# Three groups of 128x128 transposes moved from TensorE to DMA in a hybrid attention and scan layer

## The edit

Three groups of transposes as DMA transfers.

The normalised rows (128 transfers of 128x256), B (32 of 128x512) and the attended rows (32 of 128x512) are transposed by a DMA with `transpose=True` on the SP queue, from SBUF to SBUF. The matmuls with the identity and the copies out of PSUM go. The stores to `mixs` come one step (one block of queries) later than the transposes. `yn` and `ysm` get a third buffer. `openb` keeps a PSUM bank that is being filled from being given out again.

```diff
     def nextP():
         pbank[0] += 1
+        if pbank[0] % 2 == openb[0]:
+            pbank[0] += 1
         return pbank[0] % 2
...
     def gen_vz(hp):
         for t in range(16):
-            bk = nextP()
+            bk = openb[0] = nextP()
...
+            openb[0] = None
             vz_evac(bk, hp, t)
...
             def tr_B():
-                bk = nextA()
-                bv = banks[bk].bitcast(BF16)
-                for cc in range(4):
-                    TR(bv[:, cc * 128:(cc + 1) * 128], BT[par][:, cc * 128:(cc + 1) * 128], ident_bf[:, :],
-                       [b_BT[par], b_const], [bkb[bk]], signal=(cc == 3))
-                CPY("act", B_tok[par][:, :, :].rearrange("p a b -> p (a b)"), bv[:, 0:512], [bkb[bk]], [b_Btok[par]])
-                yield 0.3
+                p.dma("sp", [(B_tok[par][:, :, :], BT[par][:, :])], "btr%d" % par, reads=[b_BT[par]],
+                      writes=[b_Btok[par]], transpose=True)
...
-            yield from tr_B()
             yield from conv_tok(0)
+            tr_B()
             yield from conv_tok(1)
...
         def post_tr(n):
+            i3 = n % 3
+            p.dma("sp", [(ysm[i3][:, :, :], yn_bf[i3][:, :])], "ytr%d" % i3, reads=[b_yn[i3]], writes=[b_ysm[i3]],
+                  transpose=True)
+
+        def post_st(n):
             g, c, par, cq, i2 = idx(n)
-            xbv = banks[4].bitcast(BF16)
-            for j in range(2):
-                TR(xbv[:, j * 128:(j + 1) * 128], yn_bf[i2][:, j * 128:(j + 1) * 128], ident_bf[:, :],
-                   [b_yn[i2], b_const], [bkb[4]], signal=(j == 1))
-            CPY("act" if n % 2 else "dve", ysm[i2][:, :, :].rearrange("p a b -> p (a b)"), xbv[:, 0:256],
-                [bkb[4]], [b_ysm[i2]])
+            i3 = n % 3
             bm = Buf("mix")
-            mix_toks.append(p.dma("sp", [(mixs[c, :, 8 + 2 * g:10 + 2 * g, :], ysm[i2][:, :, :])],
-                                  "ysm%d" % i2, reads=[b_ysm[i2]], writes=[bm]))
+            mix_toks.append(p.dma("sp", [(mixs[c, :, 8 + 2 * g:10 + 2 * g, :], ysm[i3][:, :, :])],
+                                  "ysm%d" % i3, reads=[b_ysm[i3]], writes=[bm]))
             b_mix[c].append(bm)
...
         def O_tr(h, g):
             s = g % 2
-            bk = nextP()
             a3 = (4 * h + g) % 3
-            bv = banks[bk].bitcast(BF16)
-            for qb in range(4):
-                TR(bv[:, qb * 128:(qb + 1) * 128], atg[s][:, qb, :], ident_bf[:, :], [b_atg[s], b_const], [bkb[bk]],
-                   signal=(qb == 3))
-            CPY("act", attst[a3][:, :], bv[:, 0:512], [bkb[bk]], [b_att[a3]])
+            p.dma("sp", [(attst[a3][:, :].rearrange("p (a b) -> p a b", a=4),
+                          atg[s][:, :, :].rearrange("p a b -> p (a b)"))], "attr%d" % a3, reads=[b_atg[s]],
+                  writes=[b_att[a3]], transpose=True)
+            stq.append((h, g))
+            if len(stq) > 1:
+                O_st(*stq.pop(0))
+
+        def O_st(h, g):
+            a3 = (4 * h + g) % 3
             bm = Buf("mix")
...
-        for n in range(128 + LAG + 1):
+        for n in range(128 + LAG + 2):
...
-            if n > LAG:
+            if LAG < n < 128 + LAG + 1:
                 post_tr(n - LAG - 1)
+            if n > LAG + 1:
+                post_st(n - LAG - 2)
```

More of the change, by code:

```diff
@@ L438, in build_program @@
     pbank = [0]
+    openb = [None]
     def nextP():
         pbank[0] += 1
+        if pbank[0] % 2 == openb[0]:
+            pbank[0] += 1
         return pbank[0] % 2
@@ L762, in build_program @@
         ysm = [RD1.alloc([128, 2, 128], BF16, "ysm%d" % i) for i in range(2)]
+        yn_bf.append(RA.alloc([128, 256], BF16, "yn2"))
+        ysm.append(RA.alloc([128, 2, 128], BF16, "ysm2"))
         w_ex = RD2.alloc([128, 8, D], BF16, "w_ex")
@@ L784, in build_program @@
         b_t2 = bufs("t2", 2); b_uf = bufs("uf", 6); b_carry = Buf("carry"); b_prev = Buf("prev")
-        b_yn = bufs("yn", 2); b_ysm = bufs("ysm", 2); b_ss = bufs("ss", 8); b_rstd = bufs("rstd", 8); b_nrw = Buf("nrw")
+        b_yn = bufs("yn", 3); b_ysm = bufs("ysm", 3); b_ss = bufs("ss", 8); b_rstd = bufs("rstd", 8); b_nrw = Buf("nrw")
         b_junk = Buf("junk")
@@ L853, in proj @@
                 slab, bs = slabs[k % 4], b_slab[k % 4]
-                bk = nextA()
+                bk = openb[0] = nextA()
                 for kc in range(16):
@@ L1018, in post_yn @@
             i8 = n % 8
-            STT("dve", yn_bf[i2][:, :], uf[n % 6][:, :], rstd[:, i8:i8 + 1], normw[g % 2][:, :], ALU.mult, ALU.mult,
-                [b_uf[n % 6], b_rstd[i8], b_normw[g % 2]], [b_yn[i2]])
+            i3 = n % 3
+            STT("dve", yn_bf[i3][:, :], uf[n % 6][:, :], rstd[:, i8:i8 + 1], normw[g % 2][:, :], ALU.mult, ALU.mult,
+                [b_uf[n % 6], b_rstd[i8], b_normw[g % 2]], [b_yn[i3]])
         def post_tr(n):
+            i3 = n % 3
+            p.dma("sp", [(ysm[i3][:, :, :], yn_bf[i3][:, :])], "ytr%d" % i3, reads=[b_yn[i3]], writes=[b_ysm[i3]],
+                  transpose=True)
+        def post_st(n):
             g, c, par, cq, i2 = idx(n)
-            xbv = banks[4].bitcast(BF16)
-            for j in range(2):
-                TR(xbv[:, j * 128:(j + 1) * 128], yn_bf[i2][:, j * 128:(j + 1) * 128], ident_bf[:, :],
-                   [b_yn[i2], b_const], [bkb[4]], signal=(j == 1))
-            CPY("act" if n % 2 else "dve", ysm[i2][:, :, :].rearrange("p a b -> p (a b)"), xbv[:, 0:256],
-                [bkb[4]], [b_ysm[i2]])
+            i3 = n % 3
             bm = Buf("mix")
-            mix_toks.append(p.dma("sp", [(mixs[c, :, 8 + 2 * g:10 + 2 * g, :], ysm[i2][:, :, :])],
-                                  "ysm%d" % i2, reads=[b_ysm[i2]], writes=[bm]))
+            mix_toks.append(p.dma("sp", [(mixs[c, :, 8 + 2 * g:10 + 2 * g, :], ysm[i3][:, :, :])],
+                                  "ysm%d" % i3, reads=[b_ysm[i3]], writes=[bm]))
             b_mix[c].append(bm)
@@ L1241, in O_tr @@
                 b_mix[t].append(bm)
+        stq = []
         gen = None
```

## What the kernel has to compute

```python
def hybrid_mixer(x, w_in, b_forget, conv_w, conv_b, dt_bias, a_log, d_skip, ssd_norm_w, w_out):
    proj = x @ w_in                                              # (b, l, 10280)
    q, k, v, f_logit, z_att, z_ssd, xbc, dt_raw = jnp.split(proj, _split_points(PROJ_SIZES), axis=-1)
    log_f = jax.nn.log_sigmoid(f_logit + b_forget)
    att = fox_attention(q, k, v, log_f)                          # 8 heads x 128, causal
    att = att * jax.nn.silu(z_att)
    xbc = jax.nn.silu(causal_depthwise_conv(xbc, conv_w, conv_b))
    xs, Bm, Cm = jnp.split(xbc, [D_SSD, D_SSD + SSD_GROUPS * D_STATE], axis=-1)
    dt = jax.nn.softplus(dt_raw + dt_bias)
    y = ssd_chunked(xs, dt, -jnp.exp(a_log), Bm, Cm)             # 8 groups, chunks of 128 tokens
    y = y + d_skip[:, None] * xs
    y = gated_group_rmsnorm(y, z_ssd, ssd_norm_w)
    mixed = jnp.concatenate([att, y], axis=-1)                   # (b, l, 3072)
    return mixed @ w_out

x = layer_norm(alpha * x + hybrid_mixer(x, ...), ln_g, ln_b)
```

## The kernel as it stood

| | |
|---|---|
| median of 3 runs | 1987.95 us |
| the profiled execution | 1988.22 us |
| its span, slowest core | 1986.7 us (cores: 1970.5 to 1986.7) |
| TensorE busy | 1867.1 us (94%) |
| VectorE, ScalarE, GpSimd busy | 998.4, 777.5, 546.7 us |
| granted TensorE clock, mean by core | 0.985 to 0.99 |
| transfers of the SP queue | 108.82 MB, 19.0% of the 16 engines' time |

### Its profile

The page is one execution under the profiler, slowest core; times in us unless marked ns, Lnnn a source line. Parts: engine busy times, 40 slices in busy tenths (PEclk is TensorE's granted clock), DMA queues, the critical chain, the costliest instruction groups (busy, mean ns, idle before and its releaser), DMA issues.

```text
span 1986.7 us, 35920 instructions; the slowest of 8 cores (1970.5 to 1986.7 us)
## 1 busy us (share of the span) xinstructions
PE 1867.1 (94%) x12310; PEld 1044.2 (53%) x12310; DVE 998.4 (50%) x2241; ACT 777.5 (39%) x1914; POOL 546.7 (28%) x730
## 2 busy tenths in 40 slices
PE   6997899999999888999999999999999997999997
PEld 2444444445444454666666666666666563444443
DVE  0033222222222334767677676767666665556555
ACT  1222433443444564555555555555545551000000
POOL 3000000000000004555555555655555550000000
PEclk9998999999999998999999999999999998999998
DMA  9909043441801501342525242432544446444431
GB/s 149 132 6 140 12 72 54 67 70 38 114 6 30 107 12 41 69 98 61 116 62 112 61 93 66 89 90 56 115 145 85 130 126 219 157 135 138 154 122 59
DMA packets 93444, 179.32 MB, mean 90 GB/s; under 512 B 25096, under 2 KB 51880, under 8 KB 86448
## 3 DMA queue, kind: packets, MB, share of 16 engines
q0 software_dynamic: 19392, 68.20, 21.5%
q1 hardware_dynamic: 73872, 108.82, 19.0%
HBM read 215.27 MB, written 42.22 MB: 130 GB/s over the span
## 4 chain that ended last, share of the span: by engine, by line
PE 85%; DMA 5%; ACT 4%; DVE 3%; issue 3%; SPq 0%; POOL 0%; DVEq 0%; ACTq 0%; POOLq 0%
PE bank L338 83%; DMA vz_slab<-wpack 2%; PE bank L341 2%; ACT P L350 1%; ACT tt L350 1%; DMA abc_r<-acs_d 1%; DVE MT_r L354 1%; DMA w_out_bf<-wob 1%; DVE xt L364 1%; ACT vp L369 1%; DMA mixs<-ysm_r 1%; SPq L111 0%; DMA lnb<-cpack 0%; DVE gz L364 0%; DVE atg L364 0%
## 5 line engine op out<-in xcount | busy, mean ns | idle before, releaser
L338 PE MATMUL bank<-xT_bf,slab 128*128 128x512 bf16 x2048 | 483.6, 382 | 20.1 <-DMA xT_bf<-xT 18.1
L338 PEld LDWEIGHTS bank<-xT_bf,slab 128*128 128x128 bf16 x2048 | 195.7, 98 | 234.4 <-issue 30.7
L338 PE MATMUL bank<-vz_slab,xT_bf 128*128 128x512 bf16 x1024 | 247.5, 385 | 22.9 <-DVE gz L364 13.3
L338 PE MATMUL bank<-w_out_bf,mb 128*128 128x512 bf16 x1024 | 236.4, 384 | 0.0
L338 PE MATMUL bank<-xT_bf,slab_r 128*128 128x512 bf16 x1024 | 235.7, 380 | 0.0
L350 ACT ACTIVATE dec_r<-abc_r,nb_tok 128x128 bf16<-128x128 f32 x512 | 205.0, 400 | 36.9 <-ACT dec_r L350 1.9
L350 ACT ACTIVATE tt<-bank 128x512 f32<-128x512 f32 (+1 forms) x256 | 139.1, 543 | 143.0 <-PE bank L338 135.8
L354 POOL TENSOR_TENSOR t_r<-t_r,xd_r 128x256 f32<-128x256 f32 x120 | 99.8, 831 | 342.1 <-DVE t_r L354 335.1
L338 PEld LDWEIGHTS bank<-vz_slab,xT_bf 128*128 128x128 bf16 x1024 | 98.4, 99 | 132.5 <-issue 33.8
L338 PEld LDWEIGHTS bank<-w_out_bf,mb 128*128 128x128 bf16 x1024 | 100.9, 99 | 121.8 <-issue 5.2
L354 POOL TENSOR_TENSOR abc_r<-abc_r,mask 128x512 f32<-128x512 f32 x128 | 148.9, 1163 | 22.6 <-DMA abc_r<-acs_d 22.0
(11 more groups left out here) (146 smaller groups left out, 2704.4 us busy)
## 6 DMA issues: line engine op xcount, KB each, us to landing
abc_r<-acs_d SPq DMA_DIRECT2D x128, 256.0 KB, 3.5
slab<-wpack POOLq DMA_DIRECT2D x20, 1024.0 KB, 10.9
xt<-x_tok SPq DMA_DIRECT2D x16, 1024.0 KB, 6.6
out<-xt SPq DMA_DIRECT2D x64, 256.0 KB, 2.5
wob<-w_out POOLq DMA_DIRECT2D x24, 512.0 KB, 25.6
slab_r<-wpack POOLq DMA_DIRECT2D x12, 1024.0 KB, 10.7
mb<-mixs SPq DMA_DIRECT2D x16, 768.0 KB, 5.3
xT_bf<-xT POOLq DMA_DIRECT2D x16, 512.0 KB, 44.8
```

What stands on the lines that cost most here:

```text
L338: return p.op("pe", lambda e: e.matmul(outap, lhsT, rhs, start=start, stop=stop), reads, writes, signal)
```

## A guess before measuring

TensorE was taken to bound the kernel where the change acts; 29 us of transposes and 12 us of attention waits sum to 41 us, giving 1947 us, expected between 1922 and 2010.

## Timing with the edit

Faster: a run takes 2.8% less time than it did.

The changed kernel takes 1931.72 us (median of 4 runs, 1929.88 to 1933.39). Its ratio to the kernel before is 0.9717, 95% interval [0.9694, 0.9741]: 2.8% faster, 56 us. Some executions come out several per cent longer, with a lower granted clock on the cores of one die; every time here is the median of the others. The profiled execution has a span of 1931.8 us on its slowest core (cores: 1916.5 to 1931.8), at mean granted clocks of 0.984 to 0.989, as before the change.

The account below looks back on a forecast made before the run.

Parts of the forecast that it names:

- What bounds the kernel: TensorE bounds where the change acts: busy 571 of 580 us in the steady scan, 484 of 530 us in attention.
- Array time: On TensorE, 512 transposes removed at 57 ns each save 29 us, with nothing put in their place there.
- The waits of attention: TensorE's waits in attention for atg, gz and P, 34 us together, were to shrink by 12 us.
- the wait for `atg`: In attention, TensorE's 4.8 us wait for atg before the transposes of attended rows was to vanish.
- the order of the two projection banks: In attention, the 7.4 us gz wait shrinks: no transpose takes the other bank and sends the next unit back.
- the ScalarE copy ahead of an exponential: In attention, the 22.2 us wait for P shrinks a little, without a 512-column copy between two exponentials.
- SP should seldom stand waiting: On the SP queue, three small transposing transfers fit into a 6.9 us scan step; stores come a step later.
- the forecast's rival: Each transposing transfer holds SP 6 us; scan steps take 8 us, time near 2088 us; slower by over 2%: 0.20.

## Review

### Why the prediction was right, and what it mis-sized

**What bounds the kernel: right.** The forecast said that TensorE bounds both stages and that work taken off it comes off the time. The kernel went from 1987.95 to 1931.72 us, and with each part put back its stages alone returned to within 1.2 us of the length that they had before.

**The main cause.** With the transposes of the attended rows put back on TensorE alone, attention went from 549.7 to 579.9 us (580.8 before the change) and the kernel to 1966.3 us. With those of yn and B put back alone, the scan went from 870.5 to 889.2 us, the last stage from 327.3 to 336.7 us, and the kernel to 1960.5 us. So by the medians of the cores about 31 us of the 56 come from the attended rows, and about 26 us from yn and B. On the slowest cores it is 27.0 us in attention and 32.5 us in scan and last stage, less 4.6 us that they lose at the start and between the stages. By the times of the kernels the two parts give 34.6 and 28.8 us, more than the 56 in sum: with the attended rows put back, the slowest core also waited 9.2 us for a transposed B.

**Array time: near, and a little short.** The forecast took 55 to 60 ns for one transpose from the distance to the next matmul, and not the listed 219 ns: 29 us for 512. TensorE's busy time fell by 38 us. In the scan, 384 at 57 ns are 22 us; scan and last stage together became 26.2 us shorter, 68 ns for each. What makes the other 4 us was not tested. The Trainium skill, "TensorE: Matmul & The Clock Gate", Part 4: PE-mode transpose, gives about 390 ns for a 128x128 transpose in isolation and 275 ns in a kernel. The trace doesn't agree for a stream of matmuls: 219 ns listed, 55 to 60 ns until the next one starts.

**The waits of attention: the term that was mis-sized.** The sum was 41 us, and 56 came: 12 of the 15 us between them are attention. The forecast put 12 us on the waits of TensorE that would go, and 19 us on attention with its 7 us of array time; it was 31 us. Named rightly were the three causes: the wait for `atg`, the order of the two projection banks (seen as the wait for gz) and the ScalarE copy ahead of an exponential (the wait for P). Too small was the size. The forecast read the waits from 250 us on. There the wait for gz is 7.4 us; over the whole of attention it is 13.3 us, and it fell by 9.8 us on the quicker cores. With P and the smaller waits TensorE waited 18.3 us less there. The wait for `atg` was smaller than it looked: 3.3 of its 4.8 us lie behind attention, where the changed kernel waits for the scan's first tile instead, and that stretch became 1.4 us longer.

Each cause, added alone to the changed kernel, lengthens attention: the spoilt order of the two projection banks by 19.3 us, the matmuls with their wait for `atg` by 16.8 us, the ScalarE copy by 12.8 us. All three together cost 30.2 us, not 48.9. One reason shows in the waits: with the order spoilt alone TensorE waits 21.9 us for a projection bank on core 1, with all three 15.2 us: there the transposes stand between two projections, and the bank is emptied meanwhile. Another is that the kernels with matmuls or copy added still transpose by DMA, and VectorE makes `atg` late there. So the shares of the three can't be told from these runs: the bank order is worth 9.0 us taken away from the three and 19.3 us added alone, matmuls and copy together 10.9 and 21.2 us. The bank order is neither work nor transfer: a third user of a pair of alternating PSUM banks turned the next projection back to the bank just filled.

**"SP should seldom stand waiting": right for the steady scan, wrong in attention and at the scan's end.** A transposing transfer of normalised rows held SP for about 1.16 us in the median and landed in 3.2 us, so the forecast's rival, 6 us of the queue for each, did not come about: with a store at 0.52, a load of `abc` at 0.32 and a quarter of B's transpose a step takes SP some 2.3 us of 6.8. TensorE waited 0 to 1.6 us in all, by core, for a transposed B.

In attention, single transfers of attended rows held SP for up to 11.7 us. VectorE then waits for the `atg` buffer that such a transfer has yet to read, which it never did before the change. In the changed kernel, on the slowest core (us in total, times, longest):

```profile
DVE atg L364 <- DMA attst<-atg: 14.5, 3, 6.1
```

One transfer held SP for 11.5 us from 497.6 us on; VectorE waited 6.0 us and began the next `atg` at 517.4 us, the gate behind it came late, and TensorE stood 3.3 us. The four cores with attention of 550.4 to 554.3 us are those where the longest such hold is 11.0 us or more; on the four with 548.5 to 549.0 us it is at most 8.5 us. Why SP was held so long is not shown, and a third buffer of `atg` was not tried.

At the end of the scan SP issues the loads of the last stage ahead of the transposes. SP's timeline of the changed kernel (start, duration of the issue):

```profile
1572.29 14.50 SPq L111 DMA_DIRECT2D w_out_bf<-wob  x4
1586.84 0.42 SPq L111 DMA_DIRECT2D xt<-x_tok  x1
1587.31 0.43 SPq L111 DMA_DIRECT2D lng<-cpack  x1
1587.78 0.43 SPq L111 DMA_DIRECT2D mb<-mixs  x1
1588.25 0.66 SPq L111 DMA_DIRECT2D xt<-x_tok  x1
1589.06 1.17 SPq L111 DMA_TRANSPOSE ysm_r<-yn_r  x1
```

VectorE's timeline there, and then TensorE's:

```profile
1588.96 0.42 DVE L354 TENSOR_TENSOR t_r<-t_r,bank 128x256 f32<-128x256 f32 x1
1600.17 0.48 DVE L364 SCALAR_TENSOR_TENSOR yn_r<-uf_r,rstd_r,normw_r 128x256 bf16<-128x256 f32 x1 [10.79 <-DMA ysm_r<-yn_r]
...
1603.55 0.41 DVE L354 TENSOR_TENSOR MT_r<-dec_r,cb_bf_r 128x512 bf16<-128x512 bf16 x1
```

```profile
1604.11 0.37 PE L338 MATMUL bank<-xs_tok_r,MT_r 128*128 128x64 bf16 x4 [10.40 <-DVE MT_r L354]
```

The transpose issued at 1589.06 us, behind loads of 512 to 1024 KB, lands 11.0 us later in the chain of work. VectorE waits 10.8 us for the `yn` buffer that it reads, makes MT late (a tile of the scan that TensorE reads), and TensorE stands 10.4 us. As much was lost there before, in another form: 2.9 us for MT, and 7.4 us for `ysm` in bank 4 after the scan's last step. So the wait moved from the last stage into the scan, and most of the 8.2 us by which the last stage became shorter is this: scan and last stage have to be taken together. That another buffer of `yn` or a later load would save these 10 us was not tried.

### What to carry to other kernels

Before moving a small step off the bounding engine, list what else it takes there: the turn of a shared PSUM bank, a copy ahead of another engine's critical instruction, a wait in the engine's order. Here the matmuls' own array time in attention was, by the estimate, 7 us of 31. Read the waits over the whole stage: the window from 250 us on showed 7.4 of 13.3 us. Price a part both ways, added alone and taken away from the whole, and don't add up the single prices: the bank order gave 19.3 and 9.0 us. After such a move, look at where the new queue meets its large transfers and at the buffers that a transfer holds: the steady scan showed nothing, while in attention VectorE waited 14.5 us for buffers on the slowest core.

### What the runs showed of the hardware

In the median a transposing transfer held SP's queue for nearly the same time whether it was of 128x256 (1.16 us) or of 128x512 elements (1.17 us for B, 1.28 us for the attended rows), and 2.2 times as long as a store of normalised rows in the same kernel (0.52 us). The issues of the changed kernel on SP (duration in ns: least, median, longest; first and last start):

```profile
L111 SPq DMA_TRANSPOSE ysm_r<-yn_r x128: 1152/1155/3437, 774.2 to 1657.5; - x128
L111 SPq DMA_DIRECT2D mixs<-ysm_r x128: 324/515/1617, 781.9 to 1660.1; - x128
```

```profile
L111 SPq DMA_TRANSPOSE B_tok_r<-BT_r x32: 1173/1173/7175, 699.3 to 1568.2; - x32
```

```profile
L111 SPq DMA_TRANSPOSE attst<-atg x32: 1174/1276/11732, 182.5 to 724.9; - x32
```

Landing took 2.3 us at the least, about 3 us in the median, and at the most 13.3 us for yn and 35.5 us for the attended rows. The Trainium skill, "VectorE: DVE Perf Modes", The three transpose paths, gives 1309 ns for a 128x128 transpose by DMA. No run here has that size; two to four such blocks in one transfer, in a kernel with other traffic, took 3.0 to 3.2 us. The packets of the hardware queue went from 73,872 to 145,552 for 16.8 MB more, 234 bytes each in the mean, and its share of the engines' time from 19.0% to 24.4%; the median landing of `abc` did not change.
